# Repeated products taken out of the routing of a mixture of experts, and the softmax weights formed later

### Which function is being tuned?

```python
coarse = (xt @ coarse_w + coarse_b)
p_coarse = jax.nn.softmax(coarse, axis=-1)
gsel = jnp.argmax(coarse, axis=-1)
g_onehot = jax.nn.one_hot(gsel, MOE_GROUPS)
p_g = jnp.sum(p_coarse * g_onehot, axis=-1, keepdims=True)
fine = (jnp.einsum('nd,gde->nge', xt, fine_w) + fine_b)
fine_sel = jnp.einsum('ng,nge->ne', g_onehot, fine)
top_v, top_i = lax.top_k(fine_sel, 2)
w_top = p_g * jax.nn.softmax(top_v, axis=-1)
...
for e in range(N_EXPERTS):
    he = jax.nn.silu(xt @ w_gate[e]) * (xt @ w_up[e])
    y = y + combine[:, e:e + 1] * (he @ w_down[e])
```

### Which lines change?

Both groups of repeated products are taken out. The products that count the rows of each expert write bank 6 instead of bank 5, and VectorE waits for them apart from the ranks (`rank_mm` 2). The softmax and the weights by expert (`C`) move from ahead of the keys to behind the first one-hot and the keys of the remaining sets; its operations are the same.

```diff
-            def repeat(n, width):
-                for _ in range(n):
-                    mm(ps[0][:, 0:width], ones[:, :], hN[:, 0, 0:width], start=True, stop=True)
-
-            repeat(5, 512)
             pe.wait_ge(r_exp, 1)
             mm(ps[5][:, 0:32], prefix, M[:, 0, :], start=True, stop=True)
             mm(ps[5][:, 32:64], prefix, M[:, 1, :], start=True, stop=False)
-            mm(ps[5][:, 32:64], ones[:, :], M[:, 0, :], start=False, stop=True)
-            mm(ps[5][:, 64:96], ones[:, :], M[:, 0, :], start=True, stop=False)
-            mm(ps[5][:, 64:96], ones[:, :], M[:, 1, :], start=False, stop=True).then_inc(rank_mm, 1)
+            mm(ps[5][:, 32:64], ones[:, :], M[:, 0, :], start=False, stop=True).then_inc(rank_mm, 1)
+            mm(ps[6][:, 64:96], ones[:, :], M[:, 0, :], start=True, stop=False)
+            mm(ps[6][:, 64:96], ones[:, :], M[:, 1, :], start=False, stop=True).then_inc(rank_mm, 1)
...
-            repeat(4, 256)
             pe.wait_ge(p_ready, 1)
             pe.wait_ge(x2c_kept, 2)
             gather_first(0)
...
             link(tt(df[:, :, 0:4], cz[:, :, 0:4], mx[:, :, 0:1].broadcast_to([P, TB, 4]), SUB), r_exp)
-            dve.wait_ge(r_expd, 1)
-
-            link(V.tensor_reduce(sm.unsqueeze(2), ex[:, :, 0:4], AX.X, ADD))
-            link(stt(sm.unsqueeze(2), ex[:, :, 4:5], 1.0, sm.unsqueeze(2), ADD, MUL))
-            link(V.reciprocal(w0_, sm))
-            link(tt(w1_.unsqueeze(2), w0_.unsqueeze(2), ex[:, :, 4:5], MUL))
-            for tb in range(TB):
-                link(ts(C[:, tb, 0:32], M0[:, tb, :], w0_[:, tb:tb + 1], None, MUL))
-                link(stt(C[:, tb, 0:32], M1[:, tb, :], w1_[:, tb:tb + 1], C[:, tb, 0:32], MUL, ADD))
             dve.wait_ge(rank_mm, 1)
             rank = ps[5][:, 0:64].rearrange("p (b e) -> p b e", b=TB)
 
-            count_e = ps[5][:, 64:96]
+            count_e = ps[6][:, 64:96]
...
             link(one_hot(Pm, 0), p_ready)
 
             ov, alone = by_triple(over), step[:, 0:TRIPLES]
+            dve.wait_ge(rank_mm, 2)
             link(ts(over, count_e, float(TILE), None, ALU.is_gt))
...
             keys(sets_b, triples_b)
 
+            dve.wait_ge(r_expd, 1)
+            ...
             link(stt(CR, chosen.unsqueeze(1).broadcast_to([P, TB, N_EXPERTS]), -float(TILE), rank, MUL, ADD))
```

More of the change, by code:

```diff
@@ L1984, in _ @@
             keys(sets_b, triples_b)
+            dve.wait_ge(r_expd, 1)
+            link(V.tensor_reduce(sm.unsqueeze(2), ex[:, :, 0:4], AX.X, ADD))
+            link(stt(sm.unsqueeze(2), ex[:, :, 4:5], 1.0, sm.unsqueeze(2), ADD, MUL))
+            link(V.reciprocal(w0_, sm))
+            link(tt(w1_.unsqueeze(2), w0_.unsqueeze(2), ex[:, :, 4:5], MUL))
+            for tb in range(TB):
+                link(ts(C[:, tb, 0:32], M0[:, tb, :], w0_[:, tb:tb + 1], None, MUL))
+                link(stt(C[:, tb, 0:32], M1[:, tb, :], w1_[:, tb:tb + 1], C[:, tb, 0:32], MUL, ADD))
             link(stt(CR, chosen.unsqueeze(1).broadcast_to([P, TB, N_EXPERTS]), -float(TILE), rank, MUL, ADD))
```

### Where does the old version spend its time?

One profiled execution on the slowest core, in us unless ns is written; L12 is line 12 of the kernel. 1 busy time (PEld: TensorE's weight loads), 2 busy tenths in 40 slices (PEclk: granted clock), 3 DMA queues, 4 the chain that ended last, 5 costly groups with the idle time before them and its releaser, 6 DMA issues.

```text
span 666.4 us, 10066 instructions
## 1 busy us (share of the span) xinstructions
PE 549.7 (82%) x4300; PEld 279.8 (42%) x4300; DVE 223.0 (33%) x430; ACT 108.5 (16%) x189; POOL 23.3 (3%) x66
## 2 busy tenths in 40 slices
PE   3999999988999999498697778969868588598684
PEld 2888787755447344123132232412414124124131
DVE  7899799877858211001010010100101001001013
ACT  2323631226224110000001000100010000000013
POOL 2043000000010000000000000000000000000000
PEclk9999999999998999888798798989889889798799
DMA  8963030471129899999999999999999999999992
GB/s 333 422 275 147 3 128 12 148 301 81 64 73 375 310 429 426 427 429 430 427 425 426 430 426 429 426 428 429 430 426 427 427 430 427 426 429 427 418 381 99
DMA packets 24204, 223.31 MB, mean 335 GB/s; under 512 B 3424, under 2 KB 3552, under 8 KB 10720
## 3 DMA queue, kind: packets, MB, share of 16 engines
q1 hardware_dynamic: 24160, 222.65, 80.6%
HBM read 221.59 MB, written 1.05 MB: 334 GB/s over the span
## 4 chain that ended last, share of the span: by engine, by line
PE 48%; DMA 41%; DVE 6%; issue 2%; ACT 1%; SPq 1%; DVEq 0%; ACTq 0%
DMA spread<-in_w_down 39%; PE banks L1106 15%; PE banks L679 11%; PE banks L906 4%; PE banks L1110 3%; PE banks L811 2%; PE banks L778 1%; DMA ring<-in_w_in 1%; SPq L462 1%; PE banks L1028 1%; PE banks L1044 1%; PE banks L1151 1%; PE banks L1065 1%; PE banks L1073 1%; PE banks L1052 1%
## 5 line engine op out<-in xcount | busy, mean ns | idle before, releaser
L1106 PE MATMUL banks<-ring,spread 128*32 x1216 | 153.8, 664 | 60.4 <-issue 49.7
L1106 PEld LDWEIGHTS banks<-ring,spread 128*32 128x32 f32 x1216 | 41.3, 120 | 171.7 <-issue 171.7
L1106 PE MATMUL banks<-spread 128*32 (+1 forms) x576 | 74.8, 678 | 25.9 <-DMA spread<-in_w_down 25.2
L1969 DVE TENSOR_TENSOR spread<-col,spread 128x256 f32<-128x256 f32 x22 | 9.3, 421 | 246.2 <-PE banks L1106 219.7
L679 PE MATMUL banks<-xs,ring 128*128 128x256 f32 x320 | 72.0, 382 | 0.0
L679 PEld LDWEIGHTS banks<-xs,ring 128*128 128x128 f32 x320 | 60.1, 190 | 11.0 <-issue 3.2
L1106 PEld LDWEIGHTS banks<-spread 128*32 128x32 f32 x576 | 20.2, 122 | 74.4 <-issue 74.4
L2008 DVE TENSOR_TENSOR spread<-banks,spread 128x512 f32<-128x512 f32 x11 | 11.6, 1057 | 113.0 <-PE banks L1106 103.4
L1073 PE MATMUL banks<-spread,lxp 128*128 128x512 f32 x80 | 37.0, 605 | 0.0
L1417 ACT COPY spread<-banks 128x512 f32<-128x512 f32 x20 | 11.7, 586 | 139.3 <-PE banks L1044 139.3
L1044 PE MATMUL banks<-spread,sml 128*128 128x128 f32 x160 | 31.9, 281 | 0.0
(11 more groups left out here) (406 smaller groups left out, 561.6 us busy)
## 6 DMA issues: line engine op xcount, KB each, us to landing
ring<-in_w_gate SPq DMA_DIRECT2D x29, 2048.0 KB, 26.7
ring<-in_w_up SPq DMA_DIRECT2D x29, 2048.0 KB, 27.6
spread<-in_w_down SPq DMA_DIRECT2D x28, 2048.0 KB, 27.9
ring<-in_w_in SPq DMA_DIRECT2D x11, 1024.0 KB, 18.6
ring<-in_w_gate SPq DMA_DIRECT2D x12, 512.0 KB, 7.3
ring<-in_w_up SPq DMA_DIRECT2D x6, 1024.0 KB, 29.2
spread<-in_w_down SPq DMA_DIRECT2D x5, 1024.0 KB, 20.5
spread<-in_w_out SPq DMA_DIRECT2D x1, 3072.0 KB, 10.7
```

What stands on the lines that cost most here:

```text
L1106: m_ = mm(out_bank[rows, :], lhs[:, c, rows], wt, start=c == 0, stop=c == last, tile_position=(0, TILE * k))
L1969: return tt(dst.rearrange("p b (x s) -> p b x s", x=4), iota32.unsqueeze(1).unsqueeze(1).broadcast_to([P, TB, 4, TILE]), rt[:, 128:224].re ...
```

### How long did it take before?

| | us |
|---|---|
| runs | 669.02 median (667.63 to 670.67) |
| the profiled execution | 668.21, span 666.4 |
| TensorE, VectorE, ScalarE busy | 549.7, 223.0, 108.5 |
| router products (L1023), in the chain | 202.31 to 205.81 |
| masks formed, VectorE (L1929 to L1931) | 209.56 to 210.29 |
| softmax and weights by expert, VectorE (L1936 to L1942) | 211.05 to 212.93 |
| rank products, TensorE (L1032 to L1036), in the chain | 211.87 to 212.91 |
| keys and one-hot of the first set, VectorE (L1959 to L1969) | 213.02 to 214.35 |
| first gather, two quarters (L1052), in the chain | 214.72 to 216.50 |
| first quarter of the gate products (L1065), in the chain | 216.50 to 218.35 |
| DMA share and rate, 200 to 205 | 0.81, 295 GB/s |
| 215 to 220 | 0.36, 141 GB/s |
| 220 to 225 | 1.01, 349 GB/s |
| 300 to 400 | 1.01, 427 GB/s |
| TensorE idle ahead of the products that begin at 282.70 / at 312.11 | 7.53 / 3.30 |

### What was predicted before the run?

Weight loads bound the kernel after the routing, waiting for the first gate quarter's buffer. 1.6 us won against 2.0 to 2.5 lost gives 0.4 to 0.8 us later: 669.6 us, 8 in 10 between 667.6 and 672.0.

### Faster or slower?

Change in run time: +0.35%.

| | before | changed |
|---|---|---|
| median of 22 runs, us | 668.88 | 671.19 |
| lowest to highest, us | 667.21 to 671.39 | 669.54 to 673.34 |
| ratio, 95% interval | | 1.0035 (1.0024 to 1.0047) |
| profiled execution: span, us | 666.4 | 669.5 |
| mean granted clock over the span | 0.934 | 0.935 |

The changed kernel is slower by 2.3 us, 0.35%. The forecast was 669.6 us, with 667.6 to 672.0 as its range.

What follows compares the result with a forecast made beforehand.

Steps and rivals of the forecast that it cites:

- What bounds the kernel: After the routing, weight loads bind; they resume once the first gate quarter frees its buffer, at 218.3 us, almost one for one.
- The gain: Masks to first gather: three rank products instead of five and no softmax before the keys start the gather 1.6 us earlier.
- The loss: Gather and first gate quarter: 4 to 5 us at half clock after TensorE stands still lose 2.0 to 2.5 us.
- the prediction's own terms: Gather start near 213.1 us, 3.6 us at full clock, 2.0 to 2.5 us lost; stated end about 218.7 to 219.0.
- the sum: At the end of the first gate quarter: 1.6 us won against 2.0 to 2.5 lost, net 0.4 to 0.8 us later.
- the first release: First quarter of the first set's gate products gives back its buffer, at 218.3 us; a microsecond there moves the end by almost one.

Runs made afterwards that it cites:

- the eight profiled executions: One profile each of the kernel before, the changed kernel with repeats back, with narrow repeats, the kernel before with repeats out, with gather later; three of the changed kernel.
- Three executions of the changed kernel: The changed kernel unaltered, profiled three times, the second and third on another chip: 671.29, 668.70 and 670.74 us.
- the first execution of the changed kernel: Profile of the changed kernel unaltered, beside the profile of the kernel before: 671.29 us, span 669.5.
- the third: The changed kernel unaltered, profiled again on another chip: 670.74 us, span 668.9.

### Why was the prediction right in direction and too small in size?

**The main cause: with the repeated products gone nothing brings the clock back before the first gather, and the gather and the first gate products run partly at the lower level.** With the repeated products at 512 and 256 columns put back, the changed kernel takes 667.27 us; with as many products of two columns it takes 670.60, 3.3 us more. In the first the granted clock read 1.00 from the router products to the gate products, in the second 0.50 until 5.1 us after the gather began, and the first quarter of the gate products ended 3.40 us later after the masks. Taken out of the kernel before with nothing reordered, the repeated products cost 2.4 us by the ratio (1.5 to 3.3; medians 671.19 against 668.50). The reordering is no part of the loss: with the repeated products kept, the ratio to the kernel before was 0.9987 (0.9973 to 1.0002). The forecast had this mechanism, that the clock falls behind the router products and that the repeated products bring it back: in the kernel before it falls at 205.84 us and, with the wide repeats running, is back at 209.24.

**What bounds the kernel was right.** The forecast was that the weight loads wait for the first quarter of the gate products, and that a microsecond there moves the end by one. With eight more repeated products the quarter ended 3.44 us later and the kernel took 3.7 us longer (2.5 to 5.0). From the end of that quarter to the down products of the last but one set, seven of the eight profiled executions took 389.96 to 390.10 us and one 390.58, however early or late the quarter ended.

**The gain was 1.24 us, not 1.6.** The rank products were taken to be ready 1.2 us after the masks; VectorE could use them after 1.65, since each pair of 32 columns takes 0.43 us at the lower clock where it takes 0.22 at the full one. The softmax came off the path as forecast.

**The loss was of the forecast kind, but a row was misread for it.** The prediction took 4 to 5 us at half clock, or 2.0 to 2.5 us lost, from two waits in the kernel before: it read that the clock was back 3.9 us after TensorE resumed at 312.11 us, and about 5 after it resumed at 282.70. By these rows it was back at 315.06 us, 2.9 after, and at 287.76 us, 5.1 after:

```profile
287.00:288.00 1.00, 1.00 (x12) 0.62 1.04 442
...
314.00:315.00 1.00, 1.00 (x12) 0.50 0.97 410
315.00:316.00 1.00, 1.00 (x12) 0.97 1.07 459
```

So the rows allowed a loss of 1.5 to 2.5 us (an estimate, half of each time). Three executions of the changed kernel had the clock back 3.0, 3.1 and 5.5 us after the gather began and lost 1.5, 1.6 and 2.7 us; none of the three lies in the 2.0 to 2.5. With the repeated products taken out of the kernel before it was back after 5.4 us, with narrow ones in the changed kernel after 5.1. Net of the gain the changed kernel's three are 0.3, 0.35 and 1.5 us over the kernel before, where 0.4 to 0.8 was forecast (the prediction's own terms add up to 219.2 us and not 219.0 at the upper end, so to 0.9). The moment of the return differs from execution to execution by more than the whole net sum. The Trainium skill, "TensorE: Matmul & The Clock Gate", section "What's actually happening", has it that "the default state is throttled, and activity releases the throttle". The traces agree in that the clock stood at 1.00 at the gather after wide products and at 0.50 after 4.5 us of idling. It also fell with TensorE at a busy share of 1.00 (205.84 us in the kernel before, just behind the router products), which idling alone does not explain.

**The step that failed is the size of the sum: 0.4 to 0.8 us forecast, 2.3 measured (1.6 to 3.1 by the interval).** The measured 671.19 us lies in the stated range because the range, 4.4 us wide, was far wider than the sum. The sum ended at the first release, and all behind it was taken as equal. The part from the last but one set's down products to the end took 59.78, 58.22 and 59.36 us in the changed kernel and 58.12 in the kernel before; in two of the three TensorE waited 2.57 and 1.69 us for the last loads and then ran its last down products partly at the lower clock, 6.78 and 7.05 us instead of 5.63. From the masks to the end the three executions are 1.9, 0.5 and 3.3 us longer than the one profile of the kernel before, a mean of 1.9 beside the measured 2.3. On average 0.7 us of it lies between the masks and the end of the first quarter, 0.2 in the 390 us behind it, and 1.0 in the last part. In the four altered kernels that were also run, the end of the first quarter moved against the masks by about what the median moved (-1.26 and -1.2 us with the repeated products put back, +2.41 and +2.7 with them alone taken out, +2.14 and +2.1 with narrow ones, +3.44 and +3.5 with eight more); only in the changed kernel is it short of it. Three executions against one carry no more than that: single runs of the kernel before spread over 4.2 us (667.21 to 671.39).

**What stays open.** Whether the last set is slower because of the change, or by the chance of three executions. The kernels with wide repeats took 58.12, 57.88 and 58.65 us there, those without 58.22 to 59.78, which overlap, and the wait for the last load was also there with the wide repeats put back (1.29 us); no run isolated it. Nor is it settled why forming the softmax later, which brought the gather 1.0 us nearer to the masks (3.03 against 4.04), hardly showed once the repeats were out: beside their own runs of the kernel before, the changed kernel is 2.3 us slower (1.6 to 3.1) and the kernel with the repeats alone taken out 2.4 (1.5 to 3.3). These intervals would hide a gain of 1 us. One reading, only argued: while the clock stays low until a moment that the earlier start does not move, a microsecond of earlier start buys half a microsecond of work.

### What carries over to other kernels?

Products that nobody reads can be worth their time: ahead of a stretch on the critical path, look at the granted clock where it begins, and before taking filler out, price what follows at the lower clock. Filler of two columns did not do it here (670.60 us, against 667.27 with 512 and 256 columns). And a price for the clock has to be a range, because one profile shows one moment of its return out of several, as the rows of the kernel before already did (2.9 us after one wait, 5.1 after another): three executions of the same kernel lost 1.5, 1.6 and 2.7 us in the same stretch.

### What did the runs show that was not expected?

- The fall of the clock differs between executions as its return does. After the same router products it fell at 205.84 us in the kernel before, while the wide repeats ran, and not at all with the repeats in the reordered kernel. In the first execution of the changed kernel it fell 0.3 us after TensorE stopped, in the third after 2.8 us of idling.
- The price of repeated products is not constant for the same reason: the same five of 512 columns held TensorE for 6.23 us in one execution and 4.54 in another.
- With the repeated products at two columns TensorE was counted as busy (1.00 at 206 to 207 us) while the granted clock stood at 0.50.
